# FFN units of a decoder trunk: the pairs of down tiles one block product earlier, with evictions and the second down split in that order

## The diff under test

TensorE did the block products and down pairs of a unit in the order A11, S1, A12, (0,1), S2, (2,3), S3, (4,5), A22, (6,7), S4. The order is now A11, S1, (0,1), A12, (2,3), S2, (4,5), S3, (6,7), A22, S4. DVE evicts and sums in the new order, and ACT and POOL split DN1 ahead of S4. No instruction is added or taken away.

```diff
--- before.py
+++ after.py
@@ -146,7 +146,7 @@
     UNITS = U_FFN + 2
 
     LAST = FT - 1
-    BLOCKS = ("A11", "S1", "A12", "DN0", "S3", "A22", "S2", "S4", "DN1")
+    BLOCKS = ("A11", "S1", "A12", "DN0", "S3", "A22", "S2", "DN1", "S4")
     PLAIN_BLOCKS = ("A11", "A21", "A12", "A22", "DN0", "DN1")
     LAST_BLOCKS = ("A11", "S1", "A12", "S3", "A22", "DN0", "S2", "DN0_END", "DN1", "S4", "DN1_END")
     W_SLOT = {"A11": 0, "S3": 0, "S1": 1, "A22": 1, "A12": 2, "S2": 2, "S4": 2, "DN0": 3, "DN1": 3}
@@ -1699,22 +1699,22 @@
                         wait(pe, e1_ready, l, 4)
                     pe.wait_ge(dn_ev.sem, dn_ev.at(l, KT * (f - 1)) + 2 * KT * i)
                     block_product(f, "S1", i, up_banks)
+                    down_tiles(f, i, down_banks, (0, 1))
                     pe.wait_ge(p1_copied.sem, p1_copied.at(l, f - 1) + 2 * i)
                     block_product(f, "A12", i, up_banks)
-                    down_tiles(f, i, down_banks, (0, 1))
+                    down_tiles(f, i, down_banks, (2, 3))
                     if f == 2:
                         wait(pe, e_ready, l, 4)
                     block_product(f, "S2", i, up_banks)
-                    down_tiles(f, i, down_banks, (2, 3))
+                    down_tiles(f, i, down_banks, (4, 5))
                     if f == 2:
                         wait(pe, e_ready, l, 8)
                     block_product(f, "S3", i, up_banks)
-                    down_tiles(f, i, down_banks, (4, 5))
+                    down_tiles(f, i, down_banks, (6, 7))
                     if f == 2:
                         wait(pe, e_ready, l, 12)
                     pe.wait_ge(c_sum.sem, c_sum.at(l, 5 * (f - 2) + 2) + 10 * i)
                     block_product(f, "A22", i, up_banks)
-                    down_tiles(f, i, down_banks, (6, 7))
                     pe.wait_ge(c_sum.sem, c_sum.at(l, 5 * (f - 2) + 3) + 10 * i)
                     block_product(f, "S4", i, up_banks)
 
@@ -2279,7 +2279,7 @@
                     for name in ("S3", "A22", "S2"):
                         block_hi_part(act, l, f, name, i)
                     gate_silu(f, i, up_banks)
-                    for name in ("S4", "DN1"):
+                    for name in ("DN1", "S4"):
                         block_hi_part(act, l, f, name, i)
                     for name in ("A11", "S1"):
                         block_hi_part(act, l, f + 1, name, i)
@@ -2981,15 +2981,15 @@
 
                     up_banks, down_banks = 4 * (f % 2), 4 - 4 * (f % 2)
                     down_part(f, down_banks, (0, 1), i)
+                    down_part(f, down_banks, (2, 3), i)
+                    sum_b(f, i, up_banks)
                     block_sums(f, ("S4",), i)
-                    sum_b(f, i, up_banks)
-                    down_part(f, down_banks, (2, 3), i)
+                    down_part(f, down_banks, (4, 5), i)
                     block_sums(f + 1, SUMS[:2], i)
                     sum_c_d(f, i, up_banks)
-                    down_part(f, down_banks, (4, 5), i)
+                    down_part(f, down_banks, (6, 7), i)
                     block_sums(f + 1, SUMS[2:3], i)
                     up_first(f, i, up_banks)
-                    down_part(f, down_banks, (6, 7), i)
                     hid_lo_part(f, 0, i)
                     gate_second(f, i, up_banks)
                     hid_product(f, 1, t3, i)
```

## What the kernel has to compute

```python
h = rms_norm(x, norm2_g[l]) * (1.0 + sc2) + sh2
x = x + g2 * ((jax.nn.silu(h @ w_gate[l]) * (h @ w_up[l])) @ w_down[l])
```

## Baseline

| what | value |
|---|---|
| median of 3 runs | 2992.73 us (2991.05 to 2992.9) |
| the profiled execution | 2987.21 us, its span 2985.4 us |
| TensorE matmuls (PE) busy | 2902.2 us, 97% of the span |
| TensorE weight loads (PEld) busy | 2444.7 us, 82% |
| VectorE (DVE) busy | 2090.3 us, 70% |
| ScalarE (ACT) busy | 1145.4 us, 38% |
| GpSimd (POOL) busy | 1132.2 us, 38% |
| chain that ended last | PE 88%, DVE 5%, ACT 3%, POOL 2% |

### Profiler output for the unedited kernel

One profiled execution on the slowest core, in us unless ns is written; L12 is line 12 of the kernel. 1 busy time (PEld: TensorE's weight loads), 2 busy tenths in 40 slices (PEclk: granted clock), 3 DMA queues, 4 the chain that ended last, 5 costly groups with the idle time before them and its releaser, 6 DMA issues.

```text
span 2985.4 us, 40238 instructions
## 1 busy us (share of the span) xinstructions
PE 2902.2 (97%) x14200; PEld 2444.7 (82%) x14200; DVE 2090.3 (70%) x2604; ACT 1145.4 (38%) x1828; POOL 1132.2 (38%) x780
## 2 busy tenths in 40 slices
PE   6999999999989999999999999999999999999997
PEld 6888889988878888888777888998887788888886
DVE  7899688855676666666569985787535776767675
ACT  3433477751242222222342335777223323222223
POOL 0355322332644444444435442222323534343434
PEclk9999999999999999999999999999999999999998
DMA  7565300125502111111045551001341111111111
GB/s 284 169 189 191 127 9 16 50 69 199 178 26 59 50 55 49 56 49 56 29 156 157 183 183 60 13 26 38 126 151 53 44 52 53 52 53 53 53 53 64
DMA packets 279184, 263.66 MB, mean 88 GB/s; under 512 B 46737, under 2 KB 237329, under 8 KB 277650
## 3 DMA queue, kind: packets, MB, share of 16 engines
q1 hardware_dynamic: 252464, 217.66, 23.8%
q10 hardware_dynamic: 26594, 44.32, 4.0%
HBM read 218.59 MB, written 40.96 MB: 87 GB/s over the span
## 4 chain that ended last, share of the span: by engine, by line
PE 88%; DVE 5%; ACT 3%; POOL 2%; DMA 1%; issue 1%; SPq 0%; POOLq 0%; ACTq 0%; DVEq 0%
PE ps L674 16%; PE ps L676 15%; PE ps L677 15%; PE ps L1670 8%; PE ps L1672 8%; PE ps L1671 8%; PE ps L1533 3%; PE ps L1553 2%; PE ps L1554 2%; PE ps L1514 2%; PE ps L1519 2%; PE ps L1518 2%; DMA ada_rows<-in_w_ada 1%; ACT probs L2132 1%; DVE h_lo L2508 1%
## 5 line engine op out<-in xcount | busy, mean ns | idle before, releaser
L621 POOL TENSOR_TENSOR wlo<-blocks,whi 128x512 fp32r<-128x512 f32 x368 | 503.2, 1372 | 723.4 <-ACT whi L615 723.4
L2947 DVE SCALAR_TENSOR_TENSOR x_sb<-ps,mod,x_sb 128x1024 f32<-128x1024 f32 x320 | 404.6, 1280 | 240.5 <-PE ps L677 232.6
L658 POOL TENSOR_TENSOR wlo<-raw,whi 128x1024 fp32r<-128x1024 f32 (+4 forms) x157 | 237.4, 1529 | 744.4 <-ACT whi L650 744.4
L615 ACT ACTIVATE whi<-blocks 128x512 fp32r<-128x512 f32 x368 | 227.9, 629 | 753.3 <-PE ps L1672 662.1
L674 PE MATMUL ps<-h_hi,whi 128*128 128x512 f32 x832 | 283.7, 403 | 16.6 <-DVE h_lo L2508 14.9
L676 PE MATMUL ps<-h_lo,whi 128*128 128x512 f32 x832 | 275.9, 394 | 0.0
L677 PE MATMUL ps<-h_hi,wlo 128*128 128x512 f32 x832 | 275.0, 393 | 0.0
L1670 PE MATMUL ps<-h_hi,whi 128*128 128x512 f32 x640 | 249.3, 390 | 7.0 <-ACT c_part L1869 6.5
L1672 PE MATMUL ps<-h_hi,wlo 128*128 128x512 f32 x640 | 249.0, 389 | 0.0
L1671 PE MATMUL ps<-h_lo,whi 128*128 128x512 f32 x640 | 249.0, 389 | 0.0
L650 ACT ACTIVATE whi<-raw 128x1024 fp32r<-128x1024 f32 (+4 forms) x162 | 106.8, 699 | 330.0 <-PE ps L677 288.6
(11 more groups left out here) (335 smaller groups left out, 6722.9 us busy)
## 6 DMA issues: line engine op xcount, KB each, us to landing
ada_raw<-in_w_ada SPq DMA_DIRECT2D x64, 512.0 KB, 4.5
raw<-in_w_in SPq DMA_DIRECT2D x92, 256.0 KB, 5.0
blocks<-in_w_down SPq DMA_DIRECT2D x88, 256.0 KB, 2.7
blocks<-in_w_gate SPq DMA_DIRECT2D x84, 256.0 KB, 2.9
blocks<-in_w_up SPq DMA_DIRECT2D x84, 256.0 KB, 2.9
gate_scratch<-gst ACTq DMA_DIRECT2D x32, 512.0 KB, 5.0
gl<-gate_scratch SPq DMA_DIRECT2D x32, 512.0 KB, 4.4
ada_rows<-in_w_ada SPq DMA_DIRECT2D x16, 512.0 KB, 5.3
```

Source lines behind the costliest of these rows:

```text
L615: act.activation(block_view(whi, s), blocks[:, r, :], ACT.Copy).then_inc(block_hi.sem, 1)
L621: pool.tensor_tensor(block_view(wlo, s), blocks[:, r, :], block_view(whi, s).bitcast(F32), ALU.subtract)\
L658: last = pool.tensor_tensor(dst(wlo[:, s, :]), src(raw[:, s, :]), dst(whi[:, s, :].bitcast(F32)), ALU.subtract)
L2947: dve.scalar_tensor_tensor(x_sb[:, d, :], pair(banks + 2 * (d % 2)), mod[:, 5, d:d + 1], x_sb[:, d, :], ALU.mult, ALU.add).then_inc(dn_ev. ...
```

## On the chip

The kernel needs nearly the same time, 0.47% more.

| | before | after |
|---|---|---|
| median of 6 runs | 2991.89 us | 3003.98 us (3002.67 to 3009.14) |
| ratio | | 1.0047, 95% interval 1.0034 to 1.0059 |
| the profiled execution's span | 2985.4 us | 3000.9 us |
| TensorE matmuls (PE) busy | 2902.2 us, 97% | 2911.9 us, 97% |
| PE's share of the chain that ended last | 88% | 83% |

One of the six runs of the kernel before took 5340.33 us and is left out of the ratio; the other five average 2990.38 us, the six after the change 3004.56 us.

What follows compares the result with a forecast made beforehand. The prediction took TensorE, never idle in the steady FFN units, as the limit. No wait in steady units and 2 x 0.85 = +1.7 us at the entries led to 2994.5 us, range 2990 to 3003; within 0.2%: 0.77.

Steps and rivals of the forecast that it cites:

- No gain inside the steady units: FFN units of both layers: TensorE busy all 200 us of a window, so gain can come only from idle time.
- About 0.7 us is left ahead of the pair in a steady unit: Steady unit: pair one slot sooner, at 1013.13; second hidden half ready at 1012.15; about 0.7 us left, no wait.
- leaves the evictions a slot to hide in: Steady unit, behind the earlier down pair: the evictions still have a slot (some 2.7 us) to hide in.
- The entry: First looped unit, once per layer: first pair waits for DN0's low part, starts 0.85 us later than A12; +1.7 us.
- The strongest way to the other side: Unit's end on DVE: reordering delays second half 1 us or more, 38 units wait 0.3 us; 3004 us; slower: 0.18.

## Review

### Why the prediction was wrong

The prediction forecast no change, 2994.5 us, with 3003 as the upper end. The kernel took 3003.98 us, ratio 1.0047 (1.0034 to 1.0059), some 14 us more.

The main cause: in layer 1 the two DVE products that make the halves of the hidden tile are held up by GpSimd operations (the low parts of the next unit's weight blocks) that start just ahead of them. The products take 1.7 to 1.8 us instead of 0.7 to 0.85, the hidden low part is late, and the down pair, one slot earlier than before, waits for it. Each of 18 units takes 30.60 us instead of 29.92, 12.1 us in all. With GpSimd held back until each product was done, and nothing else altered, the unit was 29.92 us again and the kernel took 2991.78 us beside 2992.80 of the kernel before. Some 2 us of the 14 are left for the rest of the program, which is too little to tell from noise.

Point by point:

- *No gain inside the steady units, as TensorE is never idle there.* Right. No unit became shorter than 29.92 us.
- *About 0.7 us is left ahead of the pair in a steady unit, so no wait.* This step failed. It was read from one unit, of layer 0, and there it held: the hidden low part was done 0.99 us ahead of the pair's first matmul (924.03 and 925.02), 0.98 by the prediction's rows, and 18 units took 538.62 us before and after. Layer 1 was taken to be the same. It isn't: DVE has one more register instruction ahead of the first product there, and comes 0.04 us behind GpSimd instead of 0.05 us ahead. Putting a wait with such an instruction into layer 0 as well made that layer 30.60 us a unit and the kernel 3019.01 us.
- *The order of DVE's work at the unit's end leaves the evictions a slot to hide in.* Right for the evictions, but their place had a use that the prediction did not see. In the kernel before, the first product was held in layer 1 just as long (1.80 us), and then two evictions followed ahead of the low part; the pair came a slot later, so nobody waited for the hold-up. The change took that slack away, and the hold-up of the first product pushed the second into a hold-up of its own: with the wait added in layer 0, the second product there went from 0.85 to 1.68 us.
- *The entry: the pair starts some 0.85 us later than A12 had, +1.7 us.* Right in the start: 7.06 us after the first matmul of S1 instead of 6.28, 0.78 us in each layer. The pair's own length was mis-sized in the profiled execution: behind the wait it ran at 1.2 GHz, where A12 had run at 2.4, and the two entries cost 5.6 us. What they cost in the median is not shown: with GpSimd held at both products the pairs were as slow in the profile (5.29 and 4.45 us instead of 2.86), and the kernel was level with the kernel before, to within 3 us. With A12 first and its wait stretched to 4.12 us, the profiled execution, the longest of ten, had it at half the clock too, yet the median was 2990.74 us beside 2991.15.
- *The strongest way to the other side: DVE's order delays the second half, each of 38 units waits 0.3 us, 3004 us.* The total was that of the measurement, the way only in part: the second half was late, but by a collision and not by the order alone, in one layer and not in both, and by 0.68 us a unit and not 0.3. That the total came out alike is luck.

Two rows could have warned. In the steady stretches of 200 us that the prediction used, DVE was busy for 129.50 us in layer 0 with 140 instructions, and for 134.65 us in layer 1 with 139: 5.15 us more with one instruction less. And the product's row in layer 1 of the kernel before already read 1.80 us, against 0.69 in layer 0.

What the clock does at the entry stays open. In the profiled executions, waits of 3.22 and 3.26 us ahead of A12 were followed by full rate, waits of 3.28 and 3.31 us ahead of the pair (with its weights split earlier) by half, waits of 4.05 us ahead of the pair and of 4.12 us ahead of A12 by half for part or all of the twelve matmuls. The Trainium skill, TensorE: Matmul & The Clock Gate, "Why this matters for your kernels", warns of idle gaps between bursts of matmuls, since the clock goes back to its half rate. The rows of 0.50 behind the longer waits agree; which of two nearly equal waits does it, no run here shows.

### What to carry to other kernels

When a loop is laid out twice, read one steady unit of each copy ahead of a change: the same line at 0.69 us in one and 1.80 us in the other is a race between engines, and a slack of 0.7 us is smaller than one lost race. An eviction that is moved out from between two steps of a chain takes its slack with it; sum the chain again with the longest duration that each step shows, not the median. Where DVE's operation is on the chain and GpSimd's is not, a wait on GpSimd for each such operation settles who goes first (here two waits brought back all of the 12 us, one of them two thirds), whatever a register instruction more or less does to the order.

### What the runs showed of the hardware

- A tensor_tensor of DVE with both inputs in SBUF and one of GpSimd that reads SBUF hardly overlap: the second to start waits for the first and ends 0.55 us (DVE) or 1.16 us (GpSimd) behind it, where alone they take 0.69 and 1.29 us. A start 0.02 us behind was enough (1.82 us instead of 0.69).
- An instruction that only prepares a wait's register cost DVE 0.09 us between two operations (gaps of 0.12 and 0.03 us), and in this kernel that decided 12 us.
- A wait that DVE had long met was not free when placed ahead of an operation that has another wait: the operation started 0.07 us later.
